# Taking the norms of a two-layer transformer kernel tile by tile inside the projections around them

### What does this kernel compute?

```python
def reference(...):
    for l in range(DEPTH):                      # DEPTH = 2
        ...
        hp = modulate(xp, g_norm[l, 0], sh1p, sc1p)
        hs = modulate(xs, g_norm[l, 0], sh1s, sc1s)
        ...                                     # mixer: h @ w_in, attention, ... @ w_out
        xp = xp + gt1p * mp
        xs = xs + gt1s * ms
        hp = modulate(xp, g_norm[l, 1], sh2p, sc2p)
        hs = modulate(xs, g_norm[l, 1], sh2s, sc2s)
        xp = xp + gt2p * peer_ffn(hp, peer_wq[l], peer_subkeys[l], peer_u[l], peer_v[l])
        xs = xs + gt2s * peer_ffn(hs, peer_wq[l], peer_subkeys[l], peer_u[l], peer_v[l])

def peer_ffn(h, wq, subkeys, u_tab, v_tab):     # for each token
    q = (xb @ wq).reshape(nt, P_HEADS, 2, P_QDIM // 2)
    s = jnp.einsum('thcd,hckd->thck', q, subkeys)
    ...                                         # top 16 of each head, softmax: gate, idx
    act = jax.nn.gelu(jnp.einsum('thkd,td->thk', u_tab[idx], xb)) * gate
    return jnp.einsum('thk,thkd->td', act, v_tab[idx])
```

### What was edited?

All four norms are taken tile by tile. In `out_project`, VectorE adds a tile to `x`, and while TensorE goes on with the next tile, the finished tile's sum of squares, root, scaling, transposes and shift are made (`tile_sum`, `tile_root`, `scaled`, `turn_x`, `lay`, `evac_norm`). Routing starts its first group's 512 columns when tiles 0 to 3 are laid; tile 4 is transposed behind them. The wait for the subkeys moves behind the first group, and they are loaded when the last tile is scaled. In `project` the first chunk's matmul of a tile stands between the transposes of later tiles. In layer 1 the experts' sums are added to `x` tile by tile within it (`add_experts`), in the order 2, 3, 4, 0, 1. Layer 1's first weights are loaded when the last dense matmul is done, not when `x` is. At the end each tile of `x` leaves with a transfer of its own.

```diff
+        def tiles_of(l):
+            return [0, 1, 2, 3, 4] if l == 0 else [2, 3, 4, 0, 1]
@@ TensorE
+            def turn_x(i):
+                pe.wait_ge(*me.due("xn_ready"))
+                xn = (xn0, xn1)[i % 2]
+                out = open_a()
+                for k in range(4, 8):
+                    last = tr(out[:, P * (k - 4):P * (k - 3)], xn[:, P * k:P * (k + 1)], ident)
+                last.then_inc(sem["a_full"], 1)
+                out = open_d()
+                for k in range(4):
+                    last = tr(out[:, P * k:P * (k + 1)], xn[:, P * k:P * (k + 1)], ident)
+                last.then_inc(sem["d_full"], 1)
+                laid[i] = dict(me.n)
+            def wait_laid(i):
+                pe.wait_ge(sem["d_free"], laid[i]["d_full"])
+                pe.wait_ge(sem["a_free"], laid[i]["a_full"])
-            def project(chunks):
-                copied()
+            def project(l, chunks):
+                turn_x(0)
+                turn_x(1)
                 for n, (_, w) in enumerate(chunks):
                     weights = slot()[:, 0:KD * w].rearrange("p (k n) -> p k n", k=KD)
-                    for t in range(NT):
+                    for i, t in enumerate(tiles_of(l) if n == 0 else range(NT)):
+                        if n == 0:
+                            wait_laid(i)
...
                         last.then_inc(sem["d_full" if to_d else "a_full"], 1)
+                        if n == 0 and i + 2 < NT:
+                            turn_x(i + 2)
@@ out_project
                         last.then_inc(sem["d_full"], 1)
+                        if n and t:
+                            turn_x(t - 1)
@@ route
-                copied()
-                pe.wait_ge(sem["subk_in"], 16 * (l + 1))
+                for t in range(4):
+                    wait_laid(t)
                 for g in range(16):
...
                     for at, n in ((0, 512), (512, P)):
+                        if g == 0 and at:
+                            turn_x(4)
+                            wait_laid(4)
...
+                    if g == 0:
+                        pe.wait_ge(sem["subk_in"], 16 * (l + 1))
@@ ScalarE
+            def tile_sum(t):
+                act.wait_ge(*me.due("x_tile"))
+                give(do(junk, x[:, t, :], ACT.Square, accum_out=stat[:, t:t + 1]), "ss_ready")
+                root(1, t)
+            def second_norm():
+                act.wait_ge(*me.due("mods_done"))
+                tile_sum(0)
+                for t in range(1, NT):
+                    lay(1, t - 1)
+                    tile_sum(t)
@@ SyncE
-                    sp.wait_ge(sem["x_done"], 2)
+                    sp.wait_ge(sem["v_done"], 3 + l * NG)
...
-            sp.dma_start(a["y_prompt"], x[:, 0, :]).then_inc(sem["out_y"], 16)
-            sp.dma_start(a["y_sample"].rearrange("(t p) d -> p t d", p=P), x[:, 1:NT, :]).then_inc(sem["out_y"], 16)
+            for i, t in enumerate(tiles_of(1)):
+                sp.wait_ge(sem["x_tile"], 3 * NT + i + 1)
+                sp.dma_start(a["y_prompt"] if t == 0 else a["y_sample"][P * (t - 1):P * t, :],
+                             x[:, t, :]).then_inc(sem["out_y"], 16)
@@ VectorE, project
+                def prepare(i):
+                    if l:
+                        for j in {0: (0, 1), 2: (2, 3), 3: (4,)}.get(i, ()):
+                            add_experts(l - 1, tiles[j])
+                        tile_root(tiles[i])
+                    scaled(i, tiles[i])
+                prepare(0)
+                prepare(1)
+                evac_norm(0, tiles[0])
+                evac_norm(0, tiles[1])
+                prepare(2)
+                first_chunk(0)
+                evac_norm(0, tiles[2])
+                prepare(3)
+                evac_norm(0, tiles[3])
+                prepare(4)
+                if l:
+                    dve.sem_inc(sem["x_done"], 1)
+                first_chunk(2)
+                evac_norm(0, tiles[4])
+                first_chunk(4)
@@ VectorE, out_project
+                        else:
+                            give(ins, "x_tile")
+                            if t:
+                                evac_norm(1, t - 1)
+                            tile_root(t)
+                            scaled(t, t)
+                dve.sem_inc(sem["x_done"], 1)
@@ VectorE, dense
-                for s_ in range(NS):
-                    c = int(s_ > 0)
-                    link(tt(acc[:, s_, :], acc[:, s_, :], gate[:, 1, c, :], ALU.mult))
-                    link(tt(x[:, s_, :], x[:, s_, :], acc[:, s_, :], ALU.add))
+                if l + 1 == LAYERS:
+                    for t in tiles_of(1):
+                        add_experts(l, t)
```

More of the change, by code:

```diff
@@ L233, in build_program @@
         wgu_in s_in_in ctx_in kvctx_in subk_in
-        silu_zero silu_done row_out0 row_out1 cols_in gates_in mods_done ss_ready var_ready std_ready xn_ready
+        silu_zero silu_done x_tile row_out0 row_out1 cols_in gates_in mods_done ss_ready var_ready std_ready xn_ready
         z_part z_exp la_ready exps_mul ctx_state s_ready oa_ready
@@ L425, in ada_later @@
                     spread(n - 1)
-            def norm(l, s):
-                for t in range(NT):
[L429 to L438, removed]
-            def project(chunks):
-                copied()
+            laid = {}
+            def turn_x(i):
[16 more added lines that the diff above has]
+                turn_x(1)
                 for n, (_, w) in enumerate(chunks):
                     weights = slot()[:, 0:KD * w].rearrange("p (k n) -> p k n", k=KD)
-                    for t in range(NT):
-                        to_d = (n * NT + t) % 2 == 0 and n != 2
+                    for i, t in enumerate(tiles_of(l) if n == 0 else range(NT)):
+                        if n == 0:
+                            wait_laid(i)
+                        to_d = (n * NT + i) % 2 == 0 and n != 2
                         out = open_d() if to_d else open_a()
@@ L872, in _ @@
                     ada_first()
-                else:
-                    pe.wait_ge(sem["x_done"], 2 * l)
-                norm(l, 0)
                 if l == 0:
-                    project(EVEN_CHUNKS)
+                    project(l, EVEN_CHUNKS)
                     gla()
@@ L880, in _ @@
                 else:
-                    project(ODD_CHUNKS)
+                    project(l, ODD_CHUNKS)
                     odd()
                 out_project()
-                norm(l, 1)
                 route(l)
@@ L921, in gate_rows, with first_sums @@
                     copy_a(gate[:, n // 6, c, 512 * (n % 2):512 * (n % 2) + 512])
[L923 to L928, removed]
+            def first_sums():
+                act.wait_ge(sem["x_in"], 16)
                 for t in range(NT):
@@ L934, in norm_sums, with lay, project @@
                 root(NT, 0)
-            def norm(l, s):
-                if l or s:
-                    norm_sums(l, s)
-                act.wait_ge(*me.due("mods_done"))
[L940 to L948, removed]
+            def tile_sum(t):
+                act.wait_ge(*me.due("x_tile"))
+                give(do(junk, x[:, t, :], ACT.Square, accum_out=stat[:, t:t + 1]), "ss_ready")
+                root(1, t)
+            def lay(s, t):
+                c = int(t > 0)
+                out = take_a()
+                for k in range(4, 8):
+                    ins = do(hT[:, k, P * t:P * (t + 1)], out[:, P * (k - 4):P * (k - 3)], ACT.Identity,
+                             bias=ada_col[:, s, 0, k, c:c + 1], scale=mod[:, s, k, c:c + 1])
+                give(ins, "a_free")
+            def project(l, chunks, dst):
+                tiles = tiles_of(l)
+                if l:
+                    tile_sum(tiles[0])
+                    tile_sum(tiles[1])
+                act.wait_ge(*me.due("mods_done"))
+                lay(0, tiles[0])
+                lay(0, tiles[1])
+                for i in range(2, NT):
+                    if l:
+                        tile_sum(tiles[i])
+                    if i == 4:
+                        copy_a(dst[:, tiles[1], 0:512])
+                        lay(0, tiles[3])
+                        lay(0, tiles[4])
+                        copy_a(dst[:, tiles[3], 0:512])
+                    elif i == 2:
+                        lay(0, tiles[2])
                 for n, (at, w) in enumerate(chunks):
                     for t in range(NT):
-                        if not ((n * NT + t) % 2 == 0 and n != 2):
+                        if n and not ((n * NT + t) % 2 == 0 and n != 2):
                             copy_a(dst[:, t, at:at + w], w, ACT.Silu if at == R0 and dst is pe_ else ACT.Copy)
@@ L1058, in route @@
                     copy_a(qsT[:, g % 2, 0:512])
+                    if g == 0:
+                        lay(1, 4)
                     copy_a(qsT[:, g % 2, 512:640], P)
@@ L1159, in _ @@
             give(do(silu_c[:, :, 0:2], vecs[:, S_C:S_C + 16].rearrange("p (k c) -> p k c", c=2), ACT.Silu), "silu_done")
```

(85 more changed lines are left out.)

### What does the profiler show before the change?

How to read it: one execution, slowest core, us unless ns; L and a number is a source line. 1 busy time by engine, 2 the same in 40 slices (tenths; PEclk the granted TensorE clock), 3 DMA queues, 4 the chain that set the end, 5 groups by cost and what they waited for, 6 DMA issues and landing times.

```text
span 4159.9 us, 51278 instructions
## 1 busy us (share of the span) xinstructions
PE 3653.0 (88%) x17523; PEld 2878.2 (69%) x17523; DVE 3155.3 (76%) x5979; ACT 1214.8 (29%) x1818; POOL 1938.5 (47%) x1349
## 2 busy tenths in 40 slices
PE   6985578896889999999997956895889999999997
PEld 3454255443778998889986535453778998889986
DVE  1036554576979999999998167298979999999998
ACT  1031131111733333333332133100733333333332
POOL 0000000134657767777775000034657777778775
PEclk8987689898989999999999966997989999999999
DMA  5410001342679999999997100111679999999997
GB/s 203 166 43 7 0 1 41 115 159 82 181 267 399 398 403 396 401 401 396 403 396 302 74 33 1 51 41 41 180 271 397 401 399 397 400 400 398 399 398 302
DMA packets 318724, 1013.09 MB, mean 244 GB/s; under 512 B 23351, under 2 KB 121655, under 8 KB 296089
## 3 DMA queue, kind: packets, MB, share of 16 engines
q0 software_dynamic: 149936, 546.03, 33.7%
q1 hardware_dynamic: 166882, 440.55, 28.0%
q10 hardware_dynamic: 1800, 25.24, 1.6%
HBM read 958.16 MB, written 53.56 MB: 243 GB/s over the span
## 4 chain that ended last, share of the span: by engine, by line
PE 74%; DVE 13%; issue 6%; POOL 4%; ACT 2%; DMA 1%; POOLq 0%; DVEq 0%; ACTq 0%
PE pair L831 26%; PE bank L843 17%; PE pair L843 8%; PE bank L448 6%; PE bank L780 4%; POOL arena L1283 4%; PE bank L767 3%; PE bank L367 1%; PE pair L555 1%; PE bank L629 1%; DVE arena L1687 1%; PE bank L592 1%; DVE arena L1807 1%; DVE hT L1461 1%; DMA x<-in_x 1%
## 5 line engine op out<-in xcount | busy, mean ns | idle before, releaser
L1329 POOL DMA_INDIRECT arena<-in_peer_v,picked x512 | 834.2, 1629 | 238.7 <-issue 124.6
L1329 POOL DMA_INDIRECT arena<-in_peer_u_rows,picked x512 | 758.5, 1482 | 353.1 <-DVE dots L1923 225.6
L831 PE MATMUL pair<-h_hi,u_hi 128*128 128x384 f32 x2048 | 689.3, 337 | 30.9 <-issue 30.9
L831 PE MATMUL pair<-h_hi,u_lo 128*128 128x384 f32 x2048 | 687.5, 336 | 0.0
L831 PE MATMUL pair<-h_lo,u_hi 128*128 128x384 f32 x2048 | 687.4, 336 | 0.0
L1943 DVE SCALAR_TENSOR_TENSOR gate<-arena,act,gate 128x1024 f32<-128x1024 f32 x512 | 640.9, 1279 | 6.7 <-DVE act L1935 6.6
L1923 DVE CUSTOM_DVE_ANT_0 arena<-arena 128x1024 f32<-128x1024 f32 x512 | 612.4, 1219 | 15.1 <-DVE dots L1929 15.1
L831 PEld LDWEIGHTS pair<-h_hi,u_hi 128*128 128x128 f32 x2048 | 387.5, 189 | 39.6 <-issue 33.9
L1106 ACT ACTIVATE u_hi<-ring 128x2048 fp32r<-128x2048 f32 x128 | 245.4, 1919 | 522.9 <-DMA ring<-in_peer_u 522.9
L831 PEld LDWEIGHTS pair<-h_lo,u_hi 128*128 128x128 f32 x2048 | 387.2, 189 | 6.4
L831 PEld LDWEIGHTS pair<-h_hi,u_lo 128*128 128x128 f32 x2048 | 386.9, 189 | 0.0
(11 more groups left out here) (301 smaller groups left out, 5845.2 us busy)
## 6 DMA issues: line engine op xcount, KB each, us to landing
ring<-in_peer_u SPq DMA_DIRECT2D x128, 1024.0 KB, 8.0
ring<-in_peer_v SPq DMA_DIRECT2D x128, 1024.0 KB, 9.3
routing<-arena SPq DMA_DIRECT2D x24, 2048.0 KB, 8.7
arena<-routing SPq DMA_DIRECT2D x64, 768.0 KB, 9.9
ring<-in_w_ada SPq DMA_DIRECT2D x12, 2048.0 KB, 10.5
ring<-in_w_ada ACTq DMA_DIRECT2D x12, 2048.0 KB, 7.7
ring<-in_peer_wq SPq DMA_DIRECT2D x8, 2048.0 KB, 7.8
ring<-in_w_in SPq DMA_DIRECT2D x6, 2048.0 KB, 12.7
```

The lines of the kernel that those rows point to most:

```text
L831: last = mm(pair[:, j, 0:TD], R(u[b][:, P * (KD * j + k):P * (KD * j + k + 1)]), R(h[:, k, :]), start=(k == 0 and i == 0), stop=(k == KD - ...
L1329: pool.indirect_dma_start(gathered[:, b, :], None, rows, bass.IndirectOffsetOnAxis(picked[:, n:n + 1], 0)).then_inc(sem[f"row_in{b}"], 16)
```

### What were the times without the change?

| what | us |
|---|---|
| median of 3 runs (lowest, highest) | 4166.13 (4164.41, 4169.88) |
| the profiled execution, its span | 4161.74, 4159.9 |
| TensorE busy, share of the span | 3653.0, 88% |
| VectorE busy, ScalarE busy | 3155.3, 1214.8 |
| granted TensorE clock, mean | 0.925 of full |
| first projection, layer 0: weights issued at, then to landing | 44.90, 13.5 |
| first projection, layer 0: first matmul at | 63.54 |
| output projection of layer 0: the last matmul ends about | 754.7 |
| subkeys issued in layer 0 and layer 1 at, then to landing | 756.5, 2671.7, 8.4 |
| layer boundary: last dense matmul ends, last add to `x` ends | 2265.3, 2279.6 |
| end: adds to `x` from, to, outputs issued at | 4138.0, 4151.7, 4151.7 and 4152.1 |

### What was predicted before the run?

No engine full where the change acts: a chain through VectorE, ScalarE and TensorE bounds it while TensorE mostly waits. Gains 15 + 12 + 10 + 1 + 4 = 42 us, less 2 for clock: 4126 us, range 4113 to 4142.

### Did it help?

New time over old: 0.988, so faster.

| kernel | median us | lowest to highest |
|---|---|---|
| before | 4165.27 | 4161.07 to 4169.88 (4 runs) |
| changed | 4114.18 | 4113.17 to 4119.50 (4 runs) |

The ratio is 0.988, with a 95% interval of 0.9863 to 0.9897: about 51 us faster, 43 to 57 by the interval.

What follows compares the result with a forecast made beforehand.

Steps and rivals of the forecast that it cites:

- entry into layer 1: Layer boundary: matmuls start between VectorE's five adds (13.7 us), VectorE starves TensorE, and most of 20.3 us shrinks by about 10.
- norms ahead of routing: Between output projection and routing: only one tile's chain stays exposed; 12 us back in layer 0, 15 us in layer 1.
- output: Kernel end: tiles leave from 4141 us on, only the last 0.5 MB follows the last add; 4 us back.
- ahead of layer 0's routing: Output projection to routing, layer 0: 12 us back, with subkeys asked for later and sharing queues with modulation weights.
- ahead of layer 1's routing: Output projection to routing, layer 1: 15 us back from a gap 22 us long.
- entry into layer 0: First projection: can't start before its weights (58.4 us); three transposes then lie inside the chunk; 1 us back.
- clock lost in broken-up matmuls: Matmuls broken up by other work: 2 us given back from the summed gain for lost clock.
- subkeys' part in layer 0: Layer 0's routing: subkeys asked for later, 8.4 us to land, sharing queues with 4 MB of modulation weights; 12 us gain there.
- early weight load: Layer 1's first weights, loaded earlier: gains nothing of its own, since the load landed in time before.

### Why was the prediction mostly right, and where its steps missed?

The kernel went from 4165.3 to 4114.2 us, 51 us faster; 4126 was forecast, 42 us less 2, with a range from 4113, so the measured time lies 1.2 us inside its lower end. The one large miss is the entry into layer 1, which gave 18.6 us where 10 were forecast. The main cause is that the norms' squares, roots, scaling and shifts left the path between two projections: TensorE's waits shrank at three places (ahead of both routings and ahead of layer 1's projection), while its work stayed the same (3653.0 and 3649.9 us busy). Putting the two norms ahead of routing back cost 23.0 us (4137.2), and putting the entry into layer 1 back cost 18.6 (4132.7). Those ran in a later series, beside which the kernel before had a median of 4170.9 us and not 4165.3; against a run of that series that has only layer 0's entry put back (4114.7), the two differences are 22.5 and 18.1 us, and 5.0 with the output put back. These three make 45.6 us, while that run is 56 us faster than the kernel before of its series, 47 to 67 by the 95% interval. The rest is not accounted for.

| place | forecast, us | by the two traces | part put back alone |
|---|---|---|---|
| ahead of layer 0's routing | 12 | 10.7 | 23.0 with the next |
| ahead of layer 1's routing | 15 | 13.9 | |
| entry into layer 1 | 10 | 18.6 | 18.6 |
| entry into layer 0 | 1 | 0 | 0.5 |
| output | 4 | 5.2 | 5.5 |
| clock lost in broken-up matmuls | -2 | within the rows above | |

The traces' column is taken from one instruction to the same one: from the start of the output projection to the routing's third group (layer 0: 114.4 to 103.7 us) and second group (layer 1: 106.1 to 92.2), from the last dense matmul to the projection's last (122.4 to 103.8), from the last add to the end (8.2 to 3.0). They sum to 48.4 us, and the profiled spans differ by 47.7.

**The norms ahead of routing: right in the mechanism, 24.6 us where 27 were forecast.** The prediction said that only one tile's chain would stay exposed, and that is what the timeline shows: routing begins 3.4 us behind the last projection matmul, where it was 22.6 us. One price in it was too high. It charged 1.9 us for a tile's transposes, read from a stretch in which the granted clock was 0.50. Between the projection's matmuls they cost 1.1 us (a tile's period grew from 6.9 to 8.0 us), by which four cost about 4.4 us and not 7.6; three stand there, the fourth just behind the last matmul. The waits that are left for tiles 3 and 4 are 2.5 and 1.5 us.

**The subkeys' part in layer 0: right.** They were asked for 6.8 us later (756.5 to 763.3) and landed 12.5 us after that, beside 4 MB of other weights. TensorE waited 3.05 us for them, where in layer 1, whose subkeys landed in 7.1 us, it waited 0.43 us for ScalarE. These 2.6 us are most of the 3.2 us by which layer 0 gained less than layer 1.

**The entry into layer 1: right way, but forecast at half its size.** The prediction let VectorE starve TensorE between tiles. It does not: the one wait for VectorE inside the chunk is 0.28 us. It is close for the first tile, though. Under that tile's matmuls VectorE shifts a tile, adds the sums of two more (2.9 us for one added in halves, 2.5 us for one added whole) and scales one, 8.3 us with its waits. The matmuls lasted 8.32 us at a granted clock of 0.85; at the 7.03 us of the next tile the wait would have been about 1.6 us, by an estimate from these rows. Under the second tile VectorE had 5.4 us of work against 7.03. So the distance from the last dense matmul to the first projection matmul fell from 34.7 to 13.2 us, and only about 3 us came back inside the chunk, where the transposes of three tiles stand now. In the traces each 128x512 product of float32 values is two matmul records, 0.43 us apart at a granted clock of 1.00, so 0.86 us, where a 128x512 product of the dense pass on `fp32r` operands is one record of about 0.23 us, at 1.00 too. So eight products of a tile make sixteen records and 6.9 us, and this is the time that the prediction did not set beside VectorE's.

**The early weight load: right that it gains nothing of its own, but the overlap rests on it.** With the load kept early and only the norm whole again, the first projection matmul stood 35.1 us behind the last dense one, as it had before. A kernel with the overlapped entry and the late load was not run. But the overlapped entry uses the weights 13.2 us after they are asked for, and the two loads there landed in 10.1 us (median), so only about 3 us are to spare. By the code the old trigger could not stay: VectorE signals `x_done` behind its copy of the first projection result, which needs these weights.

**The entry into layer 0: right number, wrong way.** The prediction held the first projection back until 58.4 us for its weights, by the middle of two landing times, and so left 1 us. The projection began at 56.7 with no wait for them, and the first chunk ended 5.8 us earlier (94.1 against 99.8). But that lead was gone 330 us later. Between the same two instructions of the mixer TensorE's same 653 matmuls took 95.9 us instead of 89.4, at a granted clock of 0.72 instead of 0.75, with VectorE, ScalarE and GpSimd as busy as before. With layer 0's entry put back alone the kernel took 4114.7 us, 0.5 more than with it, so the change there is worth nothing that these runs can show. The clock is not the whole account: with only the output put back, the same stretch took 145.6 us at a clock of 0.75, against 143.3 at 0.75 in the kernel before and 148.6 in the changed one. Why the stretch takes longer behind the earlier entry stays open.

**The clock in broken-up matmuls: the 2 us given back for it are shown by no run.** They were the author's estimate. In the second half of layer 0's output projection, matmuls and transposes alternated at a granted clock of 1.00 (722.0 to 757.0, TensorE busy for all of the 35.0 us). At the entry into layer 1 the first tile's 16 matmuls took 8.32 us at 0.85 and the next tile's 7.03 at 1.00; but in the kernel before, whose first chunk was not broken up, the first 8 took 5.21 us there, at 0.70, so a loss at that place is not new. The stretch ahead of layer 0's routing was granted 0.50 before, and 1.00 with the transposes between long matmuls. In the routing groups the better clock gains nothing, though. In the kernel before, the first group's 32 matmuls took 10.60 us at 0.84 where the next took 8.82 at 1.00. In the changed kernel the loss of 1.7 us moved: layer 0's second group took 10.51 us against 8.82 in the third, at a clock of 0.84 behind the wait for the subkeys, and in layer 1 the 16 matmuls that open the first group took 8.80 us against 7.11, at 0.81 behind the wait for tile 3.

**The output: right, 5.2 us by the traces where 4 were forecast.** Four of five tiles leave under the adds, and only 0.5 MB follows the last one: 3.0 us instead of 8.2. From issue to landing a transfer of 0.5 MB took 2.6 us in the changed kernel, and the one of 2 MB took 7.4 us in the kernel before.

### What carries over to other kernels?

Where a reduction over whole rows stands between two matmul stages, take it tile by tile inside the stages: here it cost little, as a tile's matmuls lasted about as long as the other engines needed for a tile, or longer (8.32 and 7.03 us against 8.3 and 5.4 at the entry into layer 1), so compare these two times before charging a stall. Take the price of the moved instructions from a stretch at the clock that they will run at: a tile's transposes were charged at 1.9 us, from a stretch granted 0.50, and cost 1.1 us at 1.00. A lead early in a chain of short waits can be lost behind it, as 5.8 us were here, so follow it to a late instruction before counting it. And where a stall goes away, look at what the matmuls behind the next stall cost before a better clock is counted as a gain.

### What was not expected of the hardware?

The same mixer instructions took 142.9 us (clock 0.76) and 143.3 (0.75) with layer 0's entry whole, and 148.6 us (0.72) in the changed kernel. Three further kernels with the overlapped entry into layer 0 took 148.7 us (0.72), 145.5 (0.73) and 145.6 (0.75) for them, so the same code ahead of these instructions left a spread of 3 us. From the first transpose on to the output projection, the first three took 631.5 to 632.9 us and the further three 629.2 to 633.3, so a lead of 5.8 us at the first chunk does not show by then.
